# Recurrence interleaved with the half blocks of the projection, later blocks staged through memory, head norms inside an unrolled attention

**Profile.** The page is one execution under the profiler, slowest core; times in us unless marked ns, Lnnn a source line. Parts: engine busy times, 40 slices in busy tenths (PEclk is TensorE's granted clock), DMA queues, the critical chain, the costliest instruction groups (busy, mean ns, idle before and its releaser), DMA issues.

```text
span 1451.3 us, 18009 instructions
## 1 busy us (share of the span) xinstructions
PE 1231.4 (85%) x6132; PEld 971.4 (67%) x6132; DVE 885.3 (61%) x1201; ACT 696.6 (48%) x951; POOL 402.9 (28%) x358
## 2 busy tenths in 40 slices
PE   3799899997999766639997379999999999999990
PEld 2689788885677555534554367777777777777770
DVE  4588421113454477561112568889988888898873
ACT  5500312113545554330111167777777777777752
POOL 5400000002910043223323123233333333333323
PEclk9889999999999978779998599999999999999995
DMA  9746111210110003032111499989776454545417
GB/s 318 221 149 219 53 46 43 58 43 7 38 30 15 0 1 117 1 116 89 73 58 58 125 396 372 373 290 363 266 227 228 122 159 130 150 139 142 147 29 260
DMA packets 106268, 205.89 MB, mean 142 GB/s; under 512 B 4713, under 2 KB 48841, under 8 KB 106225
## 3 DMA queue, kind: packets, MB, share of 16 engines
q1 hardware_dynamic: 96066, 169.51, 33.2%
q0 software_dynamic: 9488, 33.20, 9.6%
q10 hardware_dynamic: 672, 2.62, 0.5%
HBM read 172.24 MB, written 29.93 MB: 139 GB/s over the span
## 4 chain that ended last, share of the span: by engine, by line
PE 59%; DVE 15%; issue 9%; DMA 9%; ACT 7%; POOL 1%; SPq 0%; DVEq 0%; ACTq 0%; POOLq 0%
PE PS L899 8%; PE PS L690 4%; PE PS L691 4%; PE PS L692 4%; DMA wg<-in_expert_w_gate 4%; PE PS L961 4%; DVE w_lo L1761 4%; PE PS L956 4%; PE PS L957 4%; PE PS L720 3%; PE PS L942 3%; PE PS L940 3%; PE PS L941 3%; PE PS L744 2%; ACT w_hi L1269 2%
## 5 line engine op out<-in xcount | busy, mean ns | idle before, releaser
L940 PE MATMUL PS<-w_hi,XT_hi 128*128 128x512 f32 x496 | 200.5, 404 | 7.6 <-DVE w_lo L1761 6.1
L942 PE MATMUL PS<-w_hi,XT_lo 128*128 128x512 f32 x496 | 194.9, 393 | 0.0
L941 PE MATMUL PS<-w_lo,XT_hi 128*128 128x512 f32 x496 | 194.8, 393 | 0.0
L2073 POOL TENSOR_TENSOR w_lo<-wu,w_hi 128x1024 fp32r<-128x1024 f32 x31 | 74.4, 2400 | 361.2 <-ACT w_hi L1269 361.2
L1269 ACT ACTIVATE w_hi<-wu 128x1024 fp32r<-128x1024 f32 x124 | 131.5, 1063 | 49.5 <-PE PS L961 41.1
L1761 DVE TENSOR_TENSOR w_lo<-wg,w_hi 128x1024 fp32r<-128x1024 f32 x124 | 146.2, 1221 | 10.0 <-ACT w_hi L1269 7.8
L1761 DVE TENSOR_TENSOR w_lo<-wd,w_hi 128x1024 fp32r<-128x1024 f32 x124 | 145.9, 1219 | 2.1 <-ACT w_hi L1269 2.1
L1269 ACT ACTIVATE w_hi<-wg 128x1024 fp32r<-128x1024 f32 x124 | 124.5, 1059 | 23.7 <-DMA wg<-in_expert_w_gate 22.9
L1269 ACT ACTIVATE w_hi<-wd 128x1024 fp32r<-128x1024 f32 x124 | 124.1, 1062 | 0.6
L1761 DVE TENSOR_TENSOR w_lo<-wu,w_hi 128x1024 fp32r<-128x1024 f32 x93 | 111.1, 1222 | 13.1 <-ACT w_hi L1269 9.4
L690 PE MATMUL PS<-hT_hi,w_t_hi 128*128 128x512 f32 x272 | 108.9, 400 | 4.1 <-DVE w_t_lo L1406 4.1
(11 more groups left out here) (332 smaller groups left out, 2468.9 us busy)
## 6 DMA issues: line engine op xcount, KB each, us to landing
wg<-in_expert_w_gate SPq DMA_DIRECT2D x16, 2048.0 KB, 14.3
wu<-in_expert_w_up SPq DMA_DIRECT2D x16, 2048.0 KB, 13.4
wd<-in_expert_w_down SPq DMA_DIRECT2D x16, 2048.0 KB, 13.8
ada<-in_w_ada SPq DMA_DIRECT2D x16, 1024.0 KB, 5.3
w_t<-in_w_in SPq DMA_DIRECT2D x17, 512.0 KB, 3.9
ada_first<-in_w_ada SPq DMA_DIRECT2D x8, 1024.0 KB, 9.8
X<-in_x SPq DMA_DIRECT2D x1, 4096.0 KB, 13.8
acc_rows<-X SPq DMA_DIRECT2D x8, 512.0 KB, 2.6
```

Source lines behind the costliest of these rows:

```text
L940: mm(o, XT_hi[s][:, k, :], hi, start=(k == 0), stop=False)
L941: mm(o, XT_hi[s][:, k, :], lo, start=False, stop=False)
L942: m = mm(o, XT_lo[s][:, k, :], hi, start=False, stop=(k == K - 1))
L2073: G_.tensor_tensor(w_lo[:, place(p)], weights(c, 1 - s if nxt else s), w_hi[:, place(p)].bitcast(F32), ALU.subtract).then_inc(lo_pool, 1)
```

**Timings so far.**

| | before |
|---|---|
| median of 3 | 1455.08 us (1454.1 to 1455.35) |
| the profiled execution | 1453.07 us, span 1451.3 us |
| TensorE busy (matmul) | 1231.4 us, 85% |
| VectorE busy | 885.3 us, 61% |
| ScalarE busy | 696.6 us, 48% |
| GpSimd busy | 402.9 us, 28% |
| mean granted TensorE clock | 0.931 of full speed |

**Reference program.**

```python
def parallel_mixer(h, w_in, ...):
    proj = h @ w_in                                   # 1024 x 2950
    fq, fk, fv, ff, hq, hf, hi, hg, pu = jnp.split(proj, offsets, axis=-1)
    log_fox = log_sigmoid(ff + fox_f_bias)
    o_fox = fox_attention(heads(fq), heads(fk), heads(fv), log_fox)      # 6 heads x 64, 128-query blocks
    o_fox = head_rms_norm(o_fox, fox_norm_g)
    f = lower_bound + (1 - lower_bound) * sigmoid(hf)
    o_hgrn = hgrn2_chunkwise(silu(hq), 1 - f, hi, log(f))                # 6 heads, 64 x 64 state
    o_hgrn = head_rms_norm(o_hgrn, hgrn_norm_g) * silu(hg)
    o_pool = einsum('bsgc,gcd->bsgd', causal_multiscale_pool(pu), pool_w) * pool_scale
    return concatenate([o_fox, o_hgrn, o_pool]) @ w_out

def hgrn2_chunkwise(q, k, v, log_f):   # per chunk
    b = cumsum(log_f)
    scores[t, s] = sum_d q[t, d] * k[s, d] * exp(b[t, d] - b[s, d])      # s <= t
    o = scores @ v + (q * exp(b)) @ state
    state = exp(b_last) * state + (k * exp(b_last - b)).T @ v
```

**Modification.** The blocks are projected in another order: the recurrence's queries and forget gates first (6 blocks, as before, each copied by ScalarE with its activation), then the other 11 in 22 half blocks ("slots"). From slot 1 on, each slot of TensorE's program also holds one step of the recurrence: the product of one level, cut in two, sits between the slices of the half block (4, 2 and 2 of the 8 steps of K). Seven slots make one pair of heads. The half blocks of these 11 blocks no longer stay in PT: they are copied to a staging tile (first half by ScalarE, second by VectorE) and stored to memory, queries and keys to `qk_rows`, pooling input and output gates to `late_rows`; they are loaded again for the attention, which comes last now. The attention's 48 units are written out, without a loop. In them are also the norms of the heads before (squares on ScalarE, sums and scaling on VectorE, root by Ln and Exp), their transposes on TensorE, and the output gates' Silu. The last pair's norm and the two pooling products lie beside the first tile of the output projection, which takes its K blocks in the order 3 to 7, 0 to 2. The broadcast modulation rows also go through memory, since the recurrence's scores lie where they were. ScalarE's function tables are loaded by instructions of the program.

```diff
-B_FQ, B_HQ, B_PU, B_FK, B_HF, B_HG = 0, 3, 6, 8, 11, 14
-BLOCK_COLUMNS = ([AT_FQ + P * j for j in range(3)] + [AT_HQ + P * j for j in range(3)]
-                 + [AT_PU + P * j for j in range(2)] + [AT_FK + P * j for j in range(3)]
-                 + [AT_HF + P * j for j in range(3)] + [AT_HG + P * j for j in range(3)])
+B_HQ, B_HF, B_FQ, B_FK, B_PU, B_HG = 0, 3, 6, 9, 12, 14
+BLOCK_COLUMNS = ([AT_HQ + P * j for j in range(3)] + [AT_HF + P * j for j in range(3)]
+                 + [AT_FQ + P * j for j in range(3)] + [AT_FK + P * j for j in range(3)]
+                 + [AT_PU + P * j for j in range(2)] + [AT_HG + P * j for j in range(3)])
...
+    mod_rows = nc.dram_tensor("mod_rows", [1, 8 * CH], F32, kind="Internal").ap()
+    qk_rows = nc.dram_tensor("qk_rows", [2, NH * HD, S], F32, kind="Internal").ap()
+    late_rows = nc.dram_tensor("late_rows", [NB - B_PU, P, S], F32, kind="Internal").ap()
...
+            for b in range(B_FQ, NB):
+                rows, done = spill(b)
+                sp.wait_ge(stage_act, b - B_FQ + 1)
+                sp.dma_start(rows[:, 0:HALF], stage[:, 0, :]).then_inc(done[0], 16)
+                if b + 3 < NB:
+                    load_weights(b + 3)
+                sp.wait_ge(stage_dve, b - B_FQ + 1)
+                sp.dma_start(rows[:, HALF:S], stage[:, 1, :]).then_inc(done[1], 16)
...
+            def proj_slot(n, k0, k1):
+
+                if n >= SLOTS:
+                    return
+                b, h = B_FQ + n // 2, n % 2
+                if k0 == 0:
+                    pe.wait_ge(wt_lo, b + 1)
+                    if n < 2:
+                        pe.wait_ge(f_up, 1)
+                    else:
+                        pe.wait_ge((stage_act, stage_dve)[h], n // 2)
+                for k in range(k0, k1):
+                    m = proj_piece(PS[:, 6 + h, :], b, h, k)
+                if k1 == K:
+                    m.then_inc(proj_mm, 1)
...
+            def product(i, r, st):
+
+                if i == 0 and r == 0:
+                    pe.wait_ge(pt_up, 5)
+                pe.wait_ge(rq_up, 7 * i + r + (1 if r < 4 else 2))
+                if r < LEVELS:
+                    d, _ = use(i, f"L{r}")
+                    pair_products(i, r, st, d, d)
+                else:
+                    left, n = use(i, "bk")
+                    right, _ = use(i, "bq")
+                    pe.wait_ge(exp_up, n)
+                    pair_products(i, r, st, left, right)
...
+            for n in range(SLOTS + 1):
+                i, u = divmod(n - 1, PER_PAIR)
+                proj_slot(n, 0, 4)
+                if i >= 0 and i < PAIRS and u < PRODUCTS:
+                    product(i, u, 0)
+                proj_slot(n, 4, 6)
+                if i >= 0 and i < PAIRS and u < PRODUCTS:
+                    product(i, u, 1)
+                proj_slot(n, 6, 8)
+                if u == 0 and i > 0:
                     outputs(i - 1)
-                level_product(i, 2)
-                turn_kd(i)
-                level_product(i, 3)
-                state_products(i)
-                level_product(i, 4)
-                base_product(i)
-            outputs(PAIRS - 1)
-
-
-            for j in range(4 * PAIRS):
-                g, r = j // (2 * PAIRS), j % (2 * PAIRS)
-                src = (ON, HO)[g]
-                if r == 0:
-                    pe.wait_ge(on_up, g + 1)
-                    if g == 0:
-                        pe.wait_ge(ho_out, PAIRS)
-                if j >= 8:
-                    pe.wait_ge(mT_act, j - 7)
+                if i >= 0 and u == 3:
+                    turn_kd(i)
+                if i >= 0 and u == 4:
+                    state_products(i)
...
+            for n in range(UNITS + 2):
+                if n < UNITS:
+                    fox_scores(n)
+                    if n >= 8 and n % 8 < 2:
+                        turn_heads(n // 8 - 1, n % 8, 2 * (n % 8) + 1)
+                if 1 <= n <= UNITS:
+                    fox_transpose(n - 1)
+                if n >= 2:
+                    fox_values(n - 2)
...
-                for k in range(K):
+                for k in (3, 4, 5, 6, 7, 0, 1, 2):
+                    if t == 0 and k == 4:
+                        pe.wait_ge(o_out, UNITS)
+                        pool_product(1)
+                    if t == 0 and k == 6:
+                        pe.wait_ge(pool_out, 2)
+                    if t == 0 and k == 0:
+                        for half in range(2):
+                            turn_heads(2 * PAIRS - 1, half, 4 + half)
+                        pe.wait_ge(mT_act, 2 * PAIRS - 2)
+                    if t == 0 and k == 2:
+                        pe.wait_ge(mT_act, 2 * PAIRS)
                     w = wo_a[:, k, :] if k < 6 else wo_b[:, k - 6, :]
                     for h in range(2):
                         m = mm(PS[:, t % 2 * 2 + h, :], PT[:, k, tokens(t)],
-                               w[:, h * CH:(h + 1) * CH], start=(k == 0), stop=(k == K - 1))
+                               w[:, h * CH:(h + 1) * CH], start=(k == 3), stop=(k == 2))
...
+            def stage_half(b):
+                k = b - B_FQ
+                act.wait_ge(proj_mm, 2 * b + 1)
+                if k == 0:
+                    act.wait_ge(f_up, 1)
+                elif k <= 2 * PAIRS:
+                    act.wait_ge(qk_out[0], 16 * k)
+                else:
+                    act.wait_ge(late_out[0], 16 * (k - 2 * PAIRS))
+                A(stage[:, 0, :], PS[:, 6, :], ACT.Copy,
+                  scale=float(HD) ** -0.5 if b < B_FK else 1.0).then_inc(stage_act, 1)
 
...
+            for n in range(SLOTS + 1):
+                i, u = divmod(n - 1, PER_PAIR)
+                if n % 2 == 1:
+                    stage_half(B_FQ + n // 2)
+                elif n >= 2 and B_FQ + n // 2 + 1 < NB:
+                    weights_hi(B_FQ + n // 2 + 1)
+                if u == PER_PAIR - 1:
+                    if i + 1 < PAIRS:
+                        decay_halves(i + 1)
+                elif i >= PAIRS:
+                    continue
+                elif u == 0:
+                    decay(i, "L1")
+                elif u == 1:
+                    merge_blocks(i, 0)
+                    if i > 0:
+                        head_out(i - 1)
+                    decay(i, "L2")
+                elif u == 2:
+                    merge_blocks(i, 1)
+                    decay_to_end(i)
+                    decay(i, "L3")
+                elif u == 3:
+                    decay_ends(i)
+                    decay(i, "L4")
+                elif u == 4:
+                    act.wait_ge(kdT_mm, i + 1)
+                    if i > 0:
+                        act.wait_ge(ds_mm, i)
+                    A(kdT[:].rearrange("p c t -> p (c t)"),
+                      PS[:, 4:6, :].rearrange("p b e -> p (b e)"), ACT.Copy).then_inc(kdT_up, 1)
+                    decay(i, "bk")
+                    decay(i, "bq")
...
+            def norm_square(x):
+                if x >= 1:
+                    act.wait_ge(ms_up, x)
+                if x < PAIRS:
+                    act.wait_ge(ho_out, x + 1)
+                else:
+                    act.wait_ge(o_out, 16 * (x - PAIRS + 1))
+                A(sq[:], normed(x)[0], ACT.Square).then_inc(sq_up, 1)
+
+            def norm_root(x):
+                act.wait_ge(ms_up, x + 1)
+                A(norm_r[:, x, :], norm_ms[:, x, :], ACT.Ln).then_inc(act_step, 1)
+                act.wait_ge(act_step, x + PAIRS + 2)
+                A(norm_r[:, x, :], norm_r[:, x, :], ACT.Exp, scale=-0.5).then_inc(hr_up, 1)
...
+            for n in range(SLOTS + 1):
+                i, u = divmod(n - 1, PER_PAIR)
+                if n % 2 == 0 and n >= 2:
+                    stage_half(B_FQ + n // 2 - 1)
+                    if B_FQ + n // 2 + 1 < NB:
+                        weights_lo(B_FQ + n // 2 + 1)
+                if u == PER_PAIR - 1:
+                    if i >= 0:
+                        merge(i, 5)
+                    if i + 1 < PAIRS:
+                        middle(i + 1)
+                        level_sub(i + 1, 1)
+                elif i >= PAIRS:
+                    continue
+                elif u < 3:
+                    level_sub(i, u + 2)
+                else:
+                    merge(i, u - 1)
+                    if u == 3:
+                        base_keys(i)
+                    if u == 4:
+                        base_queries(i)
+                    if u == 5:
+                        carry_states(i)
...
+            def norm_sum(x):
+                v.wait_ge(sq_up, x + 1)
+                step(V.tensor_reduce(norm_ss[:, x, :], sq[:].rearrange("p t h d -> p (t h) d"), AX.X,
+                                     ALU.add))
+                if x < PAIRS:
+                    V.tensor_scalar(norm_ms[:, x, :], norm_ss[:, x, :], 1.0 / HD, EPS, ALU.mult,
+                                    ALU.add).then_inc(ms_up, 1)
+                    return
+                i = x - PAIRS
```

(197 more changed lines are left out.)

644 lines of the change are left out of this document (232 added, 412 removed).

**Outcome.** The edit saved 4.5% of the run time.

| | before | after |
|---|---|---|
| median | 1454.95 us (1454.1 to 1455.35, 4 runs) | 1388.94 us (1387.2 to 1390.41, 4 runs) |
| ratio to before, 95% interval | | 0.9549 [0.9533, 0.9566] |
| span of the profiled execution | 1451.3 us | 1385.4 us |
| mean granted TensorE clock | 0.931 | 0.950 |

The kernel became 66.0 us faster.

A forecast was written before the change was run, and what follows sets the result against it. It took projection and attention as bound by TensorE, the recurrence by waits for handoffs between levels. Terms -62 - 24 + 7 + 5 - 7 + 14 = -67, rounded to -69, gave 1386 us, range 1367 to 1408.

The forecast's parts named there:

- rounded to 69 for the clock: Whole kernel: the sum of -67 us was rounded to -69, since the clock should stay full where TensorE stays busy.
- 62 us of TensorE's work: Recurrence, between half blocks: still costs level products 37 us, three outputs 16, transposes and states 9, in place of 124.
- 14 us of waits: The 22 slots: 14 us allowed for waits, since merges, staging copies and weight splits share VectorE.
- 12 us more for norms and transposes: Attention: 7 us of head transposes and 5 us of VectorE's norms are added inside it.
- 7 us less for loop boundaries, start and pooling: Attention: gives back some 7 us for its loop boundaries, its start and the pooling products.
- 24 us less with 4 us left open: Norms and transposes after the recurrence: 4 of 27.7 us stay exposed, 24 us less.
- The bounce of 11 blocks through memory: Later projection blocks stored to memory and loaded again: a slot of slack, so no cost.
- The way to the other side: 22 slots: TensorE waits about 4 us each, clock falls, attention 15 us slower; about 1465 us; chance of slower 0.04.

**Why the prediction was right: the covered waits were the cause, and misses of 2 to 9 us in the terms nearly cancel.**

The forecast was 1386 us, between 1367 and 1408; measured were 1388.94 us. Its account was 67 us less, rounded to 69 for the clock; the measured gain is 66.0 us. The mechanism held. That the total came out within 3 us is in part luck, as the terms below show.

**The main cause.** The recurrence is a chain of handoffs between four engines (VectorE subtracts, ScalarE exponentiates, GpSimd multiplies, TensorE makes the product, the result is merged), and TensorE waited in it: 50.6 of 123.9 us before, 40.5 of them at products that waited for merges. The change puts half blocks of the projection, work that depends on nothing of it, into these waits; in the interleaved stretch TensorE is idle for 11.9 us. With the slots taken apart again (all half blocks first, then the recurrence alone) the kernel took 1420.1 us, 31.2 more. That is nearly half of the gain. The norms and transposes inside the attention are the second part: with five of six pairs' norms moved behind it the kernel took 1410.4 us, 21.4 more. With both undone it took 1442.6 us, 53.7 more, so that the two add up, and about 12 us stay for what is left: mainly that the attention comes behind the recurrence, and its operands are loaded beside the last outputs. This last attribution rests on the traces (313.2 against 328.9 us for projection, recurrence and the way to the attention); no run varied the order alone.

**The recurrence, foretold as 62 us of TensorE's work plus 14 us of waits in place of 124.** The work was the term furthest off. The last 11 of the 17 projection blocks took 122.6 us before. In the stretch that holds these 11 blocks and the recurrence TensorE was busy 188.7 us, so 66.1 us are the recurrence's, and 5.1 us more for the last of its outputs lie behind that stretch: 71.1 us, 9.1 more than foretold. Of these, 5.3 us are changes between kinds of matmul, which the forecast did not price, and 2.2 are 18 level products at 2.18 us in their two halves instead of 2.06. The waits were 11.9 us, 2.1 less than foretold. So the recurrence costs 83.0 us, and 40.9 are gained where 48 were foretold. Nearly all of it is idle time (50.6 us to 11.9), little is busy time (73.3 to 71.1). Of the idle time 7.1 us lie in the first 15 us, where nothing had been prepared yet:

```profile
235.00:250.00 15.00, 7.89 (x34) 6.01 (x32) 8.64 (x10) 9.73 (x23) 0.75 (x1) 0.92 0.13 35
...
300.00:325.00 25.00, 25.00 (x171) 20.76 (x168) 10.71 (x18) 9.96 (x24) 4.18 (x3) 1.00 0.17 53
```

The second line is what the slots look like later: TensorE never idle.

**The attention, foretold as 12 us more for norms and transposes, 7 us less for loop boundaries, start and pooling.** Both terms missed. Without norms inside the attention took 133.7 us and with them 138.5, so they cost 4.8 us and not 12, since TensorE with 125 of 134 us busy left room for VectorE and ScalarE. Of the 7 us, the start gave 6.0: TensorE was idle for 11.6 us ahead of the first scores before, and for 5.6 of 10.7 us now, with outputs of the recurrence in the rest. Writing the loop out gave back nothing that shows: 133.7 us against 131.8 for the same units in loops before (365.3 to 497.1 us), with the load of a function table and the gates' Silu now on ScalarE in the first units. The pooling products take 3.5 us of TensorE in both kernels. Together, start and units are 0.7 us longer than before (144.1 against 143.4) where 5 were foretold.

**The norms, foretold as 24 us less with 4 us left open.** Before, 27.7 us lay between the recurrence and the output projection. Now, beside the two pooling products, only a head transpose of 0.87 us lies on the chain in the first tiles of the output projection: 26.8 us less. The first 64 products of the output projection took 29.4 us before and 27.5 after, another 1.9. Together 28.8 us, 4.8 more than foretold.

**Not foreseen:** 3.5 us ahead of the projection, where two of VectorE's additions took 1.53 and 1.46 us in place of 0.70 beside GpSimd's clearing of tiles, and the additions also began 1.9 us later.

The sum by stage is 3.5 - 40.9 + 0.7 - 28.8 = -65.5 us, close to the 66.0 measured. The forecast gained 7.1 us too much at the recurrence and missed 3.5 us ahead of it; it gained 4.3 us too little at the attention, 4.8 at the norms.

**The clock.** The forecast gave it 2 us, but more of it lies in the 62 us: they count a level product at 2.06 us, a price of the faster clock, where the 18 of them took 48.9 us of busy time before at a mean clock of 0.81, 2.7 us each. Its mean in the stretch rose from 0.81 to 0.98, and the 18 products took 42.8 us; the changes between kinds of matmul took most of that back. That the clock isn't the main cause: with about 30 us of matmuls that nothing reads put ahead of the products of the recurrence alone, its clock rose from 0.79 to 0.88 and the stretch grew from 122.1 to 128.4 us; with 55 us more of busy time the clock was 0.95 and the kernel 22.5 us slower than without filler. The filler went mostly into waits and made the stretch no shorter. In the lighter of the two the level products did take 7.3 us less, but one pair's outputs ran at a clock of 0.52 and took 4.7 us more. So a gain of up to about 7 us by the clock alone stays open.

**The bounce of 11 blocks through memory, foretold as free.** Nearly. The page's HBM traffic rose from 202.2 to 215.8 MB. Once, at 365 us, VectorE waited for the store of the staged half before (3.96 us) with the next pair's subtractions behind it in its queue; TensorE, idle 1.93 of the 25 us around it, lost at most that there. The window that shows this last figure:

```profile
350.00:375.00 25.00, 23.07 (x148) 18.22 (x146) 14.55 (x31) 8.08 (x21) 3.89 (x3) 1.00 0.16 49
```

**The way to the other side** was a wait of 4 us in each of 22 slots and an attention 15 us slower, put at 1465 us. By the forecast's own terms that is 1455 - 62 - 24 + 7 + 5 - 7 + 88 + 15 = 1477 us, so the sum was wrong. It did not come: 11.9 us of idle time over 22 slots are 0.5 us each.

**What to carry to other kernels.**

A stage in which TensorE is busy 60% and no other engine is full is a chain of handoffs; price what is to be gained as its length less TensorE's work at full speed, and look for independent matmuls that can be cut to the length of its waits. That work should include the changes between the two kinds of matmul: here 71.1 us were needed where 62 were counted. Before the gain is put down to covered waits, look at what the new order does to the seams: about 12 of the 66 us stayed when interleaving and norms were both undone, by the traces mainly from loads that then lay beside other work. Small vector work placed beside a TensorE-bound stage costs less than its own length (4.8 us here for what takes 24 us alone), and alone it also leaves the matmuls behind it at a low clock (6.66 us for eight of them in place of 3.47).

**What the runs showed of the hardware.**

- A change between kinds of matmul isn't free. The first product of the projection (128x512, float32r) after a level product takes 0.43 us on the chain where its followers take 0.23. Over the 272 of that line the busy time is 114.2 us against 108.9 before, 5.3 us, while the two other lines stayed at 108 us. Whether the operand type or the 64-row operands cause it, no run tells apart.
- After a stretch with little TensorE work (9.78 of 24.1 us busy, clock 0.56) the same matmuls took 3.78 and 2.88 us in place of 1.75 and 1.72.
- Filler raised the mean granted clock of the recurrence from 0.79 over 0.88 to 0.95 without making its stretch shorter. With the lighter filler the clock was 0.52 in 16 us in which TensorE was recorded as busy throughout (16.00 us), behind 16 us with 10.06 us busy at 0.94; one pair's outputs, which ran in it, took 10.0 us in place of 5.3.
